# Local attention over five key blocks as one five-block unit, in place of four blocks with a joined corner

## The chip, the cores and the metric

The kernel runs on one core of one Trainium2 chip. The metric is the device time of one execution in microseconds (us); 0.3% of it is 5.4 us.

## The reference

One inference step of a two-layer trunk, for a prompt of 1024 tokens and 8 samples of 4 tokens. Layer 0 has sparse attention with three branches (compressed, selected, local window) beside a state-space scan, layer 1 is gated linear attention. The change lies in the prompt attention of layer 0. What that computes, for one block of 128 queries:

```python
WINDOW = 512; Q_BLOCK = 128; NSA_HEADS = 8; NSA_KV_HEADS = 2; HEAD_DIM = 64
def masked_softmax(s, mask):
    s = jnp.where(mask, s.astype(F32), -jnp.inf)
    m = jnp.max(s, axis=-1, keepdims=True)
    ...
    p = jnp.exp(s - m)
    d = jnp.sum(p, axis=-1, keepdims=True)
    return p / jnp.where(d > 0, d, 1.0)
...
dist = qpos[:, None] - wpos[None, :]
mask_w = (dist >= 0) & (dist < WINDOW) & (wpos >= 0)[None, :]
p_w = masked_softmax(jnp.einsum('bqghd,blgd->bghql', qg, kw) * scale, mask_w)
o_w = jnp.einsum('bghql,blgd->bqghd', p_w.astype(vw.dtype), vw)
g = gates.reshape(b, qb, 3, NSA_KV_HEADS, NSA_HG, 1)
o = g[:, :, 0] * o_c + g[:, :, 1] * o_s + g[:, :, 2] * o_w
```

With 1024 tokens there are 16 blocks to select and 16 are taken, so the selected branch is plain causal attention. In the local branch a query block i sees five key blocks of 128, i-4 to i: of the newest only the keys up to the query (the causal triangle), of the oldest only the keys after it (the other triangle). The two triangles together fill one block exactly.

## The kernel before

The prompt attention is `block_attn_prompt` (L938). Its work is cut into 72 **units** (L924): for each query block i of 0 to 7 one compressed unit (all heads), then four of the selected branch (`br` 0) and four of the local one (`br` 1), one for each head index `hh`. A unit holds two heads, `g` 0 and 1, one for each key-value head. Units are numbered n = 9 i + 0 to 8; the local ones of query block 4 are 41 to 44, those of 5 are 50 to 53, of 6 59 to 62, of 7 68 to 71.

Each unit goes through the same steps:

- `scores` (L1080, TensorE): a mask product (identity by a table of 0 and -1e30, in bf16) opens the last key block, then queries times keys add to it, 128 columns for each key block, up to 512 in one product. Scores lie in PSUM banks 0 to 3. The list `banks` (L963 to L967) gives a unit of up to four key blocks one bank for each head, so that two units fit and take turns (banks 0 and 1, banks 2 and 3); a unit of more than four takes all four banks. `before[n]` is the last unit that used any of the same banks, and `scores(n)` waits (`p_ready`) until that unit's two heads have been exponentiated.
- `head_max` (L1268, VectorE): the negated maximum of each head's row, for two heads one after the other.
- `head_exp` (L1194, ScalarE): the exponential into `p_att`, with the row's sum in a second small instruction.
- `turn` (L1115, TensorE): transposes `p_att` block by block into one of three turning banks (4, 5, 6), in groups of up to four; group number g uses bank 4 + g % 3 and waits until group g-3 was copied out.
- `copy_group` (L1205 on ScalarE, L1285 on VectorE): copies a group into `p_T_att`. The list `engine_of` says which engine does it, 0 for VectorE, 1 for ScalarE; groups alternate by the parity of their number, but for joined units.
- `values` (L1135, TensorE): the transposed probabilities times the values, into bank 7. `turn_coef` (L1126) turns the branch's scale factors, `copy_coef` (ScalarE) and `scale` (VectorE) apply them, GpSimd adds the branches.

TensorE runs, for n from 0 to 71, `scores(n + 1)`, `turn(n)`, `values(n - 1)` (L1174 to L1190); at some n also the coefficients of a finished branch, and eight times a product of a late modulation weight (`mod_job`), which the SP queue loads half by half. VectorE and ScalarE go over the same n, with the maxima or exponentials of unit n+1 between the copies of unit n (L1218, L1321).

**Joined units.** For the local branch of query blocks 4 to 7 (`joined(n)`, 16 units) the kernel computes the oldest key block's scores into columns 384 to 511 (`old_scores`, L1072), VectorE copies them off (`take_old`, L1257), TensorE writes the four newer blocks over the bank, and VectorE puts the old scores where the causal triangle forbids the newest block's (`join`, L1261, a copy by predicate). So a unit has 512 columns and one bank for each head:

```python
joined = lambda n: n < len(units) and units[n][0] == "att" and units[n][2] == 1 and units[n][1] >= WIN // P
counts.append(1 if kind == "cmp" else WIN // P if joined(n) else i + 1 - lo)
if counts[n] > 4:
    banks.append(((0, 1), (2, 3)))
else:
    banks.append((((0,), (1,)), ((2,), (3,)))[small % 2])
```

After the turning VectorE splits the joined block in two (a multiply by the triangle L1291, a subtract L1292), and `values` multiplies the parts by the newest and the oldest block's values (L1149 to L1158). Where the unit ahead by one leaves the banks free (`old_early`), the old scores are computed one unit earlier.

`mm` (L153) issues every matmul, so all of them carry line L154 in the profile; transposes carry their own lines (L1123, L1132).

Of the kernel before, what the change touches and what calls it, by code (L numbers as in the profile page):

```python
# [18 lines left out]
I32 = mybir.dt.int32  # L19
ALU = mybir.AluOpType  # L20
# [3 lines left out]
P = 128  # L24
# [12 lines left out]
H, G, HD = 8, 2, 64  # L37
# [900 lines left out]
def block_attn_prompt(nc, e, A, S):  # L938
# [17 lines left out]
    joined = lambda n: n < len(units) and units[n][0] == "att" and units[n][2] == 1 and units[n][1] >= WIN // P  # L956
    joins = [n for n in range(len(units)) if joined(n)]
    lows, counts, banks, before, small = [], [], [], [], 0
    for n, (kind, i, br, hh) in enumerate(units):
        lo = max(0, i - WIN // P) if br else 0  # L960
        lows.append(lo)
        counts.append(1 if kind == "cmp" else WIN // P if joined(n) else i + 1 - lo)
# [12 lines left out]
    for n, u in enumerate(units):  # L975
        blocks = [(0, g) for g in range(G)] if u[0] == "cmp" else [(b, g) for b in range(counts[n]) for g in range(G)]
        groups[n] = []
        if joined(n):
            blocks = blocks[:6] + [(None, None)] * 2 + blocks[6:]
        for x in range(0, len(blocks), 4):  # L980
            eng = (1, 1, 0)[x // 4] if joined(n) else len(engine_of) % 2
            groups[n].append((len(engine_of), slot % 8, [b for b in blocks[x:x + 4] if b[1] is not None]))
            slot += 1
            engine_of.append(eng)
            totals[eng] += 1
            order_of.append(totals[eng])
# [17 lines left out]
    with ExitStack() as ctx:  # L1004
# [7 lines left out]
        old, old_mask = sb("old_scores", [P, G, P]), sb("old_mask", [P, P])  # L1012
        old_done, old_taken, old_joined, mask_ready = (new_sem(nc, s) for s in ("old_scores_done", "old_scores_taken", "old_scores_joined", "old_mask_ready"))
# [15 lines left out]

        def old_early(n):  # L1030

            return joined(n) and before[n] <= n - 2

        def join_columns(n):

            b = banks[n][0][0]
            return e.ps[:, b:b + 2, WIN - P:WIN]

        with nc.Block() as block:
# [21 lines left out]
            def _(pe):  # L1061
# [10 lines left out]
                def old_scores(n):  # L1072
                    kind, i, br, hh = units[n]
                    pe.wait_ge(p_ready, heads_done[before[n]])
                    for g in range(G):
                        half = slice(g * HD, (g + 1) * HD)
                        last = mm(nc, e.ps[:, banks[n][g][0], WIN - P:WIN], A.QT[half, hh, i * P:(i + 1) * P], A.KT[half, br, lows[n] * P:(lows[n] + 1) * P], True, True)
                    last.then_inc(old_done, 1)

                def scores(n):  # L1080
                    kind, i, br, hh = units[n]
                    if joined(n) and not old_early(n):
                        old_scores(n)
                    elif before[n] is not None:
                        pe.wait_ge(p_ready, heads_done[before[n]])
                    tok = slice(i * P, (i + 1) * P)
                    if joined(n):
                        pe.wait_ge(old_taken, joins.index(n) + 1)
                        for g in range(G):
                            half = slice(g * HD, (g + 1) * HD)  # L1090
                            last = mm(nc, e.ps[:, banks[n][g][0], 0:WIN], A.QT[half, hh, tok], A.KT[half, br, (lows[n] + 1) * P:(i + 1) * P], True, True)
                        last.then_inc(s_done, 1)
                        return
# [8 lines left out]
                    else:  # L1102
                        nb = counts[n]
                        for g in range(G):
                            mm(nc, e.ps[:, banks[n][g][(nb - 1) // 4], (nb - 1) % 4 * P:((nb - 1) % 4 + 1) * P], e.identb, e.B["causal"], True, False)
                        for c in range(-(-nb // 4)):
                            nc_ = min(4, nb - 4 * c)
                            start = (lows[n] + 4 * c) * P
                            masked = (nb - 1) // 4 == c
# [25 lines left out]
                def values(n):  # L1135
# [5 lines left out]
                    for g, s, blocks in groups[n]:  # L1141
# [7 lines left out]
                        if joined(n):  # L1149
                            for x, (b, half) in enumerate(blocks):  # L1150
                                v = (384, 640)[br] + half * HD
                                out = e.ps[half * HD:(half + 1) * HD, bank, hh * P:(hh + 1) * P]
                                last = mm(nc, out, A.kvrow[:, lows[n] + 1 + b, v:v + HD], pT[:, s, x * P:(x + 1) * P], b == 0, False)
                            for half in range(G) if b == counts[n] - 1 else []:
                                v = (384, 640)[br] + half * HD
                                out = e.ps[half * HD:(half + 1) * HD, bank, hh * P:(hh + 1) * P]
                                last = mm(nc, out, A.kvrow[:, lows[n], v:v + HD], pT[:, s, (G + half) * P:(G + half + 1) * P], False, True)
                            continue  # L1158
# [16 lines left out]
                for n in range(len(units)):  # L1175
                    if n + 1 < len(units):
                        scores(n + 1)
                    if old_early(n + 2):
                        old_scores(n + 2)
# [74 lines left out]
            def _(dve):  # L1254
                link = make_link(dve, e.dve_step, e.dve_n)

                def take_old(n):  # L1257
                    dve.wait_ge(old_done, joins.index(n) + 1)
                    nc.vector.tensor_copy(old[:, :, :], join_columns(n)).then_inc(old_taken, 1)

                def join(n):  # L1261
                    x = joins.index(n) + 1
                    dve.wait_ge(mask_ready, 1)
                    dve.wait_ge(old_taken, x)
# [1816 lines left out]
```

## Time and profile before

| | us |
|---|---|
| three runs | 1814.78, 1809.91, 1814.37 |
| median | 1814.37 |
| profiled execution, its own time | 1808.08 |
| its span, first to last instruction | 1806.4 |
| TensorE busy | 1639.4 (91%) |
| VectorE busy | 762.0 (42%) |
| ScalarE busy | 581.8 (32%) |
| GpSimd busy | 362.6 (20%) |
| mean granted TensorE clock | 0.954 of full |

The span is the profiled execution's, and the 1.7 us between it and that execution's own time lie around the first and last instruction. A busy share is a mean over stages; the prompt attention lies at about 345 to 631 us, its query blocks 4 to 7 at about 456 to 631. In rows of the timeline a line stands for a run of like instructions, with its start, its length to the end of the last one, the engine, and in brackets the time that the engine had sat idle before and what released it. A float32 product is recorded as several matmuls, and some records are missing, so counts differ from the program's.

### The profile page before, as it was taken

To read this page: it belongs to the slowest core of one execution; us is meant where nothing else is said; L and a number is where in the kernel's file an instruction comes from. 1 tells how busy PE (TensorE), PEld (TensorE's weight loads), DVE (VectorE), ACT (ScalarE), POOL (GpSimd) and SP (SyncE) were. 2 spreads that over 40 slices of the span, in tenths; PEclk is the share of its full clock that TensorE was granted. 3 is DMA by queue.
4 is the path that set the end of the run, shared out by engine and by line. 5 is a ranking of instruction groups with operands and counts; after the bars stand their busy time and mean duration, and the time that the engine had idled before them with its cause. 6 is when DMAs were issued, how large, how long until landed. Compare 5 with 4: busy or idle time off the path is not lost. (4 is left out here: it accounts for less than half of the span.)

```text
span 1806.4 us, 26667 instructions
## 1 busy us (share of the span) xinstructions
PE 1639.4 (91%) x11237; PEld 1254.1 (69%) x11237; DVE 762.0 (42%) x1278; ACT 581.8 (32%) x1111; POOL 362.6 (20%) x236
## 2 busy tenths in 40 slices
PE   4999898899999899999999867998999989997698
PEld 4345566566666689999887646885999955553475
DVE  3211111366666676630388643324212344444443
ACT  4001111255544552222255432324422302222221
POOL 1111001011000022322488632111121200000231
PEclk9999898899999999999999878998999999998699
DMA  9222263222111011111010280203101120003521
GB/s 334 82 81 47 78 154 94 75 95 95 48 48 49 1 28 47 48 47 41 23 36 24 83 248 36 72 37 88 37 12 36 36 93 1 24 24 106 212 94 64
DMA packets 119676, 129.88 MB, mean 72 GB/s; under 512 B 16728, under 2 KB 91914, under 8 KB 119430
## 3 DMA queue, kind: packets, MB, share of 16 engines
q1 hardware_dynamic: 118950, 127.56, 22.5%
q8 instruction: 89, 1.46, 0.3%
q0 software_dynamic: 608, 0.63, 0.3%
q14 instruction: 29, 0.24, 0.0%
HBM read 107.05 MB, written 23.18 MB: 72 GB/s over the span
## 5 line engine op out<-in xcount | busy, mean ns | idle before, releaser
L154 PE MATMUL banks<-h_T_rest,w_ssd_high 128*128 128x352 f32 x480 | 156.0, 325 | 0.0
L154 PE MATMUL banks<-h_T_high,w_ssd_high 128*128 128x352 f32 x480 | 155.8, 325 | 0.0
L154 PE MATMUL banks<-h_T_high,w_ssd_rest 128*128 128x352 f32 x480 | 155.2, 323 | 0.0
L154 PE MATMUL banks<-w_attn,h_T 128*128 128x408 f32 (+5 forms) x432 | 148.3, 539 | 2.6 <-DVE h_T L570 2.6
L154 PEld LDWEIGHTS banks<-w_attn,h_T 128*128 128x128 f32 (+1 forms) x432 | 74.4, 182 | 74.8 <-issue 52.7
L154 PE MATMUL banks<-w_r,h_T 128*128 128x512 f32 (+1 forms) x320 | 117.8, 555 | 0.0
L1283 DVE TENSOR_REDUCE neg_max_att<-banks 128x1 f32<-128x512 f32 (+7 forms) x128 | 84.4, 669 | 43.8 <-PE banks L154 43.2
L154 PE MATMUL banks<-out_even_w_high,mix_high 128*128 128x512 f32 (+1 forms) x216 | 88.0, 407 | 16.2 <-DVE out_even_w_rest L2209 12.2
L1202 ACT ACTIVATE p_att<-banks,neg_max_att 128x512 f32<-128x512 f32 (+7 forms) x128 | 86.5, 678 | 25.0 <-DVE neg_max_att L1283 23.3
L154 PEld LDWEIGHTS banks<-h_T_high,w_ssd_rest 128*128 128x128 f32 x480 | 90.9, 189 | 0.0
L154 PEld LDWEIGHTS banks<-h_T_high,w_ssd_high 128*128 128x128 f32 x480 | 90.2, 188 | 0.6 <-issue 0.6
L154 PEld LDWEIGHTS banks<-h_T_rest,w_ssd_high 128*128 128x128 f32 x480 | 90.1, 188 | 0.0
L154 PEld LDWEIGHTS banks<-w_r,h_T 128*128 128x128 f32 (+1 forms) x320 | 50.3, 177 | 56.4 <-issue 54.8
L2907 DVE SCALAR_TENSOR_TENSOR gla_state<-gla_state,chunk_decay,banks 128x256 f32<-128x256 f32 x128 | 52.3, 476 | 86.0 <-PE banks L154 85.9
L154 PE MATMUL banks<-out_even_w_rest,mix_high 128*128 128x512 f32 (+1 forms) x216 | 86.8, 402 | 0.0
L154 PE MATMUL banks<-out_even_w_high,mix_rest 128*128 128x512 f32 (+1 forms) x216 | 86.7, 401 | 0.0
L1510 POOL TENSOR_TENSOR w_ssd_rest<-w_ssd,w_ssd_high 128x1024 fp32r<-128x1024 f32 x20 | 56.3, 2814 | 135.7 <-ACT w_ssd_high L1463 135.7
L154 PE MATMUL banks<-w_v_high,h_T_high 128*128 128x256 f32 (+1 forms) x288 | 81.6, 283 | 1.0 <-DVE w_v_rest L2618 1.0
L154 PE MATMUL banks<-w_v_rest,h_T_high 128*128 128x256 f32 (+1 forms) x288 | 81.2, 282 | 0.0
L154 PE MATMUL banks<-w_v_high,h_T_rest 128*128 128x256 f32 (+1 forms) x288 | 80.6, 280 | 0.0
L154 PE MATMUL banks<-k_T,q_T 64*128 64x512 f32 (+3 forms) x384 | 76.3, 499 | 4.4 <-ACT p_att L1202 2.2
L1123 PEld LDWEIGHTS banks<-const_f,p_att 128*128 128x128 f32 x512 | 54.7, 141 | 32.3 <-ACT p_att L1202 16.1
(486 smaller groups left out, 3465.4 us busy)
## 6 DMA issues: line engine op xcount, KB each, us to landing
w_mod_late<-in_w_mod_dram SPq DMA_DIRECT2D x8, 2048.0 KB, 8.0
w_ssd<-in_w_in_even_dram SPq DMA_DIRECT2D x20, 512.0 KB, 3.9
w_mod_rows<-in_w_mod_dram SPq DMA_DIRECT2D x4, 2048.0 KB, 20.8
xin<-in_x_prompt_dram SPq DMA_DIRECT2D x8, 512.0 KB, 8.1
cmp_w<-in_nsa_cmp_w_dram SPq DMA_DIRECT2D x8, 512.0 KB, 7.9
silu_z_T<-in_state_ssd_dram SPq DMA_DIRECT2D x8, 512.0 KB, 4.1
out_dram<-silu_z_T SPq DMA_DIRECT2D x8, 512.0 KB, 3.5
out_even_x_rows<-in_x_prompt_dram SPq DMA_DIRECT2D x8, 512.0 KB, 3.6
```

The source lines that it names most:

```text
L154: return nc.tensor.matmul(out, lhsT, rhs, start=start, stop=stop, skip_group_check=True)
L1123: last = nc.tensor.transpose(e.ps[:, 4 + g % 3, x * P:(x + 1) * P], src, e.ident)
L1202: nc.scalar.activation(p[:, n % 2, g, 0:counts[n] * P], head_scores(n, g), ACT.Exp, bias=neg[:, n % 4, g:g + 1], accum_out=den[:, i % 2, b ...
L1283: nc.vector.tensor_reduce(neg[:, n % 4, g:g + 1], head_scores(n, g), AX.X, ALU.max, negate=True).then_inc(neg_ready, 1)
L1510: nc.gpsimd.tensor_tensor(wlo[:, f % 2, :, :], w[:, f % 2, :, :], whi[:, f % 2, :, :].bitcast(F32), ALU.subtract).then_inc(w_rest, 1)
L2907: nc.vector.scalar_tensor_tensor(S[:, (n + 1) % NS, h, :], S[:, n % NS, h, :], Q.eb[:, h, n:n + 1], e.ps[:, j, x * LV:(x + 1) * LV], ALU.m ...
```

## The change

The joined units are gone. A local unit of query blocks 4 to 7 has five key blocks like any other unit of five: all four score banks, and a second mask product for each head, with the table `e.B["old"]`, that opens the oldest block's columns. Its groups of turnings are 4, 4 and 2 blocks, given to VectorE and ScalarE by parity. `old_scores`, `take_old`, `join`, the split after the turning, the two tiles and the four semaphores for them go. The three turning banks and the order of the loops stay.

```diff
-    joined = lambda n: n < len(units) and units[n][0] == "att" and units[n][2] == 1 and units[n][1] >= WIN // P
...
-        counts.append(1 if kind == "cmp" else WIN // P if joined(n) else i + 1 - lo)
+        counts.append(1 if kind == "cmp" else i + 1 - lo)
...
-        if joined(n):
-            blocks = blocks[:6] + [(None, None)] * 2 + blocks[6:]
         for x in range(0, len(blocks), 4):
-            eng = (1, 1, 0)[x // 4] if joined(n) else len(engine_of) % 2
-            groups[n].append((len(engine_of), slot % 8, [b for b in blocks[x:x + 4] if b[1] is not None]))
+            eng = len(engine_of) % 2
+            groups[n].append((len(engine_of), slot % 8, blocks[x:x + 4]))
...
                 def scores(n):
                     kind, i, br, hh = units[n]
-                    if joined(n) and not old_early(n):
-                        old_scores(n)
-                    elif before[n] is not None:
+                    if before[n] is not None:
                         pe.wait_ge(p_ready, heads_done[before[n]])
                     tok = slice(i * P, (i + 1) * P)
-                    if joined(n):
-                        pe.wait_ge(old_taken, joins.index(n) + 1)
...
-                        last.then_inc(s_done, 1)
-                        return
...
                         for g in range(G):
+                            if br and i >= WIN // P:
+                                mm(nc, e.ps[:, banks[n][g][0], 0:P], e.identb, e.B["old"], True, False)
                             mm(nc, e.ps[:, banks[n][g][(nb - 1) // 4], (nb - 1) % 4 * P:((nb - 1) % 4 + 1) * P], e.identb, e.B["causal"], True, False)
...
-                            masked = (nb - 1) // 4 == c
+                            masked = (nb - 1) // 4 == c or (br and i >= WIN // P and c == 0)
...
             def _(pool):
                 link = make_link(pool, e.pool_step, e.pool_n)
-                nc.gpsimd.tensor_copy(old_mask[:, :], e.B["causal"]).then_inc(mask_ready, 1)
...
                 def head_max(n, g):
                     kind, i, br, hh = units[n]
-                    if joined(n) and g == 0 and not old_early(n):
-                        take_old(n)
                     dve.wait_ge(s_done, n + 1)
-                    if joined(n) and g == 0:
-                        join(n)
...
-                        if x == 0 and old_early(n + 2):
-                            take_old(n + 2)
-                        if x < len(mine) and not joined(n):
-                            copy_group(mine[x], n)
-                    if n >= 0 and joined(n):
-                        copy_group(mine[0], n)
+                        if x < len(mine):
+                            copy_group(mine[x])
```

How this moves instructions. TensorE, query block 4, the two turns of the loop with `turn(41)` and `turn(42)`, before (`k_T,q_T` are scores, `const_f,p_att` turnings, `p_T_att,kv_rows` values, `const_f,o_scaled` turned coefficients):

```order
L154 MATMUL banks<-k_T,q_T 128x512 x2
L154 MATMUL banks<-k_T,q_T 128x128 x2
L1123 MATMUL banks<-const_f,p_att 128x128 x8
L154 MATMUL banks<-p_T_att,kv_rows 64x128 x10
L1132 MATMUL banks<-const_f,o_scaled 128x128 x4
L154 MATMUL banks<-k_T,q_T 128x512 x2
L154 MATMUL banks<-k_T,q_T 128x128 x2
L1123 MATMUL banks<-const_f,p_att 128x128 x8
L154 MATMUL banks<-p_T_att,kv_rows 64x128 x10
```

The same two turns with the change (`const_bf` are the mask products):

```order
L154 MATMUL banks<-const_bf 128x128 x4
L154 MATMUL banks<-k_T,q_T 128x512 x2
L154 MATMUL banks<-k_T,q_T 128x128 x2
L1093 MATMUL banks<-const_f,p_att 128x128 x10
L154 MATMUL banks<-p_T_att,kv_rows 64x128 x10
L1102 MATMUL banks<-const_f,o_scaled 128x128 x4
L154 MATMUL banks<-const_bf 128x128 x4
L154 MATMUL banks<-k_T,q_T 128x512 x2
L154 MATMUL banks<-k_T,q_T 128x128 x2
L1093 MATMUL banks<-const_f,p_att 128x128 x10
```

Each unit has four mask products and ten turnings where it had none and eight; the products of 128 columns were the old scores of a later unit, ahead of time, and are now the fifth block of the unit itself.

VectorE in the same stretch, from the maximum of unit 42 on, before:

```order
L1265 COPY_PREDICATED banks<-old_mask,old_scores 128x2x128
L1283 TENSOR_REDUCE neg_max_att<-banks 128x1
L1259 COPY old_scores<-banks 128x256
L1283 TENSOR_REDUCE neg_max_att<-banks 128x1
L1291 TENSOR_TENSOR p_T_att<-banks,const_f 128x256
L1292 TENSOR_TENSOR p_T_att<-banks,p_T_att 128x256
L1319 TENSOR_TENSOR o_scaled<-banks,coef_T 128x512
```

And with the change:

```order
L1225 TENSOR_REDUCE neg_max_att<-banks 128x1
L1230 COPY p_T_att<-banks 128x512
L1225 TENSOR_REDUCE neg_max_att<-banks 128x1
L1255 TENSOR_TENSOR o_scaled<-banks,coef_T 128x512
```

The copy of the second turning group now stands between the two maxima, and four instructions of 256 columns are gone.

## Rows read from the trace of the kernel before

**Rows 1.** The page: busy time of each engine, share of the span.
```profile
PE 1639.4 (91%) x11237; PEld 1254.1 (69%) x11237; DVE 762.0 (42%) x1278; ACT 581.8 (32%) x1111; POOL 362.6 (20%) x236
```

**Rows 2.** Waits of TensorE, 345 to 632 us: in total, times, longest.
```profile
PE banks L154 <- ACT p_att L1202: 8.3, 11, 1.8
```

**Rows 3.** Windows: length, busy of each engine, granted clock (PEclk), DMA share, GB/s.
```profile
443.00:631.00 188.00, 173.96 (x1912) 126.29 (x1908) 123.60 (x219) 96.77 (x222) 16.98 (x13) 1.00 0.11 35
...
900.00:910.00 10.00, 10.00 (x50) 7.90 (x50) 6.86 (x7) 2.33 (x4) 3.27 (x2) 0.66 0.01 2
```

**Rows 4.** Timeline of TensorE, query block 4: start, length, what, idle before.
```profile
467.22 0.28 PE L154 MATMUL banks<-const_bf 128*128 128x128 bf16 x2
467.44 1.35 PE L154 MATMUL banks<-k_T,q_T 64*128 64x512 f32 x8
468.72 1.31 PE L1123 MATMUL banks<-const_f,p_att 128*128 128x128 f32 x10
469.96 1.31 PE L154 MATMUL banks<-p_T_att,kv_rows 128*64 128x128 f32 x20
472.24 0.49 PE L154 MATMUL banks<-k_T,q_T 64*128 64x128 f32 x4 [0.97 <-ACT p_att L1202]
...
480.68 0.66 PE L1132 MATMUL banks<-const_f,o_scaled 128*128 128x128 f32 x4
481.26 1.35 PE L154 MATMUL banks<-k_T,q_T 64*128 64x512 f32 x8
...
484.81 1.13 PE L154 MATMUL banks<-k_T,q_T 64*128 64x512 f32 x4
485.87 1.09 PE L1123 MATMUL banks<-const_f,p_att 128*128 128x128 f32 x8
...
488.14 0.29 PE L154 MATMUL banks<-const_bf 128*128 128x128 bf16 x2
```

**Rows 5.** Timeline of VectorE and ScalarE in the round from 467.22 us.
```profile
468.83 0.82 DVE L1283 TENSOR_REDUCE neg_max_att<-banks 128x1 f32<-128x640 f32 x1 [3.43 <-PE banks L154]
...
469.85 0.69 DVE L1294 COPY p_T_att<-banks 128x512 f32<-128x512 f32 x1 [0.19 <-PE banks L1123]
...
470.46 0.81 DVE L1283 TENSOR_REDUCE neg_max_att<-banks 128x1 f32<-128x640 f32 x1
...
471.30 0.79 ACT L1202 ACTIVATE p_att<-banks,neg_max_att 128x640 f32<-128x640 f32 x1 [0.26 <-DVE neg_max_att L1283]
```

**Rows 6.** Lines 1265 and 1291: count, ns min/median/max, first and last start.
```profile
L1265 DVE COPY_PREDICATED banks<-old_mask,old_scores x16: 422/433/434, 474.4 to 623.3; 128x256 f32<-128x256 int32 x16
...
L1291 DVE TENSOR_TENSOR p_T_att<-banks,const_f x16: 411/414/426, 480.2 to 627.4; 128x256 f32<-128x256 f32 x16
```

**Rows 7.** Timeline of TensorE, query block 5: starts of four rounds.
```profile
504.08 0.28 PE L154 MATMUL banks<-const_bf 128*128 128x128 bf16 x2
...
509.40 0.28 PE L154 MATMUL banks<-const_bf 128*128 128x128 bf16 x2 [0.63 <-ACT p_att L1202]
...
514.87 0.49 PE L154 MATMUL banks<-k_T,q_T 64*128 64x128 f32 x4 [0.78 <-ACT p_att L1202]
...
531.31 0.28 PE L154 MATMUL banks<-const_bf 128*128 128x128 bf16 x2
```

**Rows 8.** Timeline of TensorE, query blocks 6 and 7.
```profile
558.64 0.49 PE L154 MATMUL banks<-k_T,q_T 64*128 64x128 f32 x4
...
562.99 0.44 PE L1123 MATMUL banks<-const_f,p_att 128*128 128x128 f32 x2 [0.51 <-DVE p_T_att L1294]
...
576.48 0.28 PE L154 MATMUL banks<-const_bf 128*128 128x128 bf16 x2
...
607.67 0.49 PE L154 MATMUL banks<-k_T,q_T 64*128 64x128 f32 x4 [0.48 <-ACT p_att L1202]
...
626.26 1.09 PE L1123 MATMUL banks<-const_f,p_att 128*128 128x128 f32 x8 [0.75 <-ACT p_att L1202]
```

More of the change, by code:

```diff
@@ L954, in block_attn_prompt @@
         closes[at["att", i, 1, HG - 1]] = (i, 2)
-    joined = lambda n: n < len(units) and units[n][0] == "att" and units[n][2] == 1 and units[n][1] >= WIN // P
-    joins = [n for n in range(len(units)) if joined(n)]
     lows, counts, banks, before, small = [], [], [], [], 0
@@ L1011, in block_attn_prompt @@
         wm, mrow = sb("w_mod_late", [P, KD, 512]), sb("mod_rows_late", [P, 2, P])
-        old, old_mask = sb("old_scores", [P, G, P]), sb("old_mask", [P, P])
-        old_done, old_taken, old_joined, mask_ready = (new_sem(nc, s) for s in ("old_scores_done", "old_scores_taken", "old_scores_joined", "old_mask_ready"))
         wm_in, gates_saved = new_sem(nc, "w_mod_late_in"), new_sem(nc, "gates_saved")
@@ L1028, in head_scores @@
             return e.ps[:, b[0]:b[-1] + 1, :].rearrange("p b n -> p (b n)")[:, 0:counts[n] * P]
[L1030 to L1037, printed above, removed]
         with nc.Block() as block:
@@ L1070, in mod_job @@
                         mod_turn(nc, e, mrow, 4 + (g + 1) % 3, 0).then_inc(t_done, 1)
[L1072 to L1078, printed above, removed]
                 def scores(n):
                     kind, i, br, hh = units[n]
-                    if joined(n) and not old_early(n):
-                        old_scores(n)
-                    elif before[n] is not None:
+                    if before[n] is not None:
                         pe.wait_ge(p_ready, heads_done[before[n]])
                     tok = slice(i * P, (i + 1) * P)
-                    if joined(n):
-                        pe.wait_ge(old_taken, joins.index(n) + 1)
-                        for g in range(G):
-                            half = slice(g * HD, (g + 1) * HD)
-                            last = mm(nc, e.ps[:, banks[n][g][0], 0:WIN], A.QT[half, hh, tok], A.KT[half, br, (lows[n] + 1) * P:(i + 1) * P], True, True)
-                        last.then_inc(s_done, 1)
-                        return
                     if kind == "cmp":
@@ L1148, in values @@
                             continue
[L1149 to L1158, printed above, removed]
                         for x, (b, half) in enumerate(blocks):
@@ L1177, in _ @@
                         scores(n + 1)
-                    if old_early(n + 2):
-                        old_scores(n + 2)
                     turn(n, groups[n])
@@ L1255, in _ @@
                 link = make_link(dve, e.dve_step, e.dve_n)
[L1257 to L1264, printed above, removed]
-                    nc.vector.copy_predicated(join_columns(n), old_mask[:, :].bitcast(I32)[:, None, :].broadcast_to([P, G, P]), old[:, :, :]).then_inc(old_joined, 1)
-                    dve.wait_ge(old_joined, x)
                 def head_max(n, g):
                     kind, i, br, hh = units[n]
-                    if joined(n) and g == 0 and not old_early(n):
-                        take_old(n)
                     dve.wait_ge(s_done, n + 1)
-                    if joined(n) and g == 0:
-                        join(n)
                     if kind == "cmp":
@@ L1283, in head_max, with copy_group @@
                         nc.vector.tensor_reduce(neg[:, n % 4, g:g + 1], head_scores(n, g), AX.X, ALU.max, negate=True).then_inc(neg_ready, 1)
-                def copy_group(grp, n):
+                def copy_group(grp):
                     g, s, blocks = grp
                     dve.wait_ge(t_done, g + 1)
-                    if joined(n):
-                        part = lambda x: pT[:, s, x * G * P:(x + 1) * G * P].rearrange("p (g t) -> p g t", g=G)
-                        src = e.ps[:, 4 + g % 3, 0:G * P].rearrange("p (g t) -> p g t", g=G)
-                        link(nc.vector.tensor_tensor(part(0), src, e.F["tri"][:, None, :].broadcast_to([P, G, P]), ALU.mult))
-                        nc.vector.tensor_tensor(part(1), src, part(0), ALU.subtract).then_inc(copied_dve, 1)
-                        return
                     nc.vector.tensor_copy(pT[:, s, 0:len(blocks) * P], e.ps[:, 4 + g % 3, 0:len(blocks) * P]).then_inc(copied_dve, 1)
```

## The prediction

> **What bounds the kernel now.** I read the page's first lines, then the waits of the stage with the change, then TensorE's timeline of that stage in order of time, and last the other engines beside one of its rounds. TensorE is busy 91% of the span and VectorE 42% [rows 1]: work taken off VectorE gains nothing unless TensorE waits for it. The prompt attention runs from about 345 to 631 us, and there TensorE waits mostly for the exponential of ScalarE, 8.3 us in 11 waits [rows 2]. Its clock is granted in full from 443 to 631 us [rows 3].
>
> I call a **round** one turn of TensorE's loop: scores of unit n+1, turnings of unit n, values of unit n-1. In [rows 4] (query block 4) a round begins where a mask or score product follows the values. The round from 467.22 to 472.24 us is an unfused one of five blocks, with all four score banks: masks 0.22 us, scores 1.28, ten turnings 1.24, values about 1.25, together 3.99 or 4.0. It takes 5.02, since 0.97 is waited for ScalarE: both heads of one unit hold banks 0 to 3 until they are exponentiated. [Rows 5] show the chain inside it: the first maximum starts at 468.83, VectorE's copy of the second turning group at 469.85, the second maximum at 470.46, the second exponential at 471.30, and TensorE goes on 0.94 later. The joined units of four blocks take two banks, so the next unit's scores go into the other two: the rounds at 484.81 and 481.26 show no wait, and take 3.33 and 3.55 us. That is the whole matter of this change: 16 units (four heads of query blocks 4 to 7, local branch) move from the second sort of round to the first.
>
> **What goes.** VectorE loses, per unit, a copy, a masked copy, a multiply and a subtract of 256 columns each; the masked copy takes 433 ns and the multiply 414 [rows 6], so about 1.7 us, 27 in all. It gets maxima over 640 columns (0.82) where they were over 512, a fifth less of which is 0.66 at the least, and one or two plain turning copies of up to 0.69 [rows 5]: some 18 us come back, 9 are saved. I cost this at nothing gained: VectorE's sum isn't what ends a round. The work that it no longer has lay beside TensorE's turnings and values, and the chain of maxima and exponentials is as long without it. TensorE loses the pair of old scores ahead of time and gets the same pair as the fifth block, so nothing either. At the first joined unit of each query block it waited for VectorE's copy of the old scores; those waits go, and lie in the old rounds that I subtract. GpSimd loses one copy of a mask at the stage's start, and the SP queue nothing; the late weight loads on it are waited for as before, with more time ahead of them.
>
> **What comes.** One more pair of mask products per unit, ahead of the scores, 0.22 (467.22 to 467.44); two more turnings, 0.22 (1.31 for ten and 1.09 for eight in [rows 4]); and the wait for the banks. A plain round has 4.20 of TensorE work then (3.99 and 0.22, against 3.33 to 3.55 now).
>
> **The round's length.** The mask pair lies ahead of the scores, thus on the chain: 5.02 + 0.22 = 5.24. That holds where the turned unit's groups go to ScalarE, VectorE, ScalarE, as at 467.22. Where they go VectorE first, the second maximum needn't wait for the second turning group. With six blocks such a round took 5.32 (504.08 to 509.40) and the other kind 5.47 (509.40 to 514.87) [rows 7], 0.15 less; so 5.09. Which kind it is follows from the parity of the group's number, counted by the change's plain alternation: turned units 40, 43, 49, 52, 59, 60 and 70 are VectorE first. TensorE's own work decides where it is more: coefficient turnings add 0.58 (480.68 to 481.26), each block above five in the turned or the summed unit 0.22, as it brings two products of 0.11.
>
> Rounds in order, the four of each query block that follow its first local scores (the ends of blocks 6 and 7 in [rows 8]):
> - query block 4: 5.09 + 5.24 + 5.24 + 5.09 = 20.66, now 472.24 to 488.14 = 15.90: +4.76;
> - block 5: the same 20.66 (its heaviest round has 5.0 of work), now 514.87 to 531.31 = 16.44: +4.22;
> - block 6: 5.40 (seven blocks turned and seven summed, 5.08, and 0.32 for a turning bank; now 0.51 at 562.99, with a masked copy of 0.43 ahead of VectorE's copy that goes, and a maximum longer by 0.16) + 5.22 (work with coefficients) + 5.09 + 5.24 = 20.95, now 558.64 to 576.48 = 17.84: +3.11;
> - block 7: 5.52 (eight and eight) + 5.44 (eight summed, coefficients) + 5.24 + 5.09 = 21.29, now 607.67 to 626.26 = 18.59: +2.70.
>
> After each four, one more set of turnings (in block 7 that of the last unit) has ten in place of eight: 4 times 0.22, +0.88. **Sum +15.7 us.** Nothing behind it can absorb this: the next stage starts on a barrier after the last output of this one, and of its loads only the first weights are issued here, long before they are used. What could: a wait on a transfer with its own clock, and there is none across the barrier.
>
> **Bounds.** The chain with two mask pairs is not in the trace. Below it is TensorE's work alone, if ScalarE were never late: by the same list 4.20 for each plain round, 4.78 with coefficients, 4.64 where six blocks are turned and summed, 5.00 where six are summed with coefficients; with the round after, blocks 4 to 7 come to +1.7, +1.8, +1.4 and +1.0, +5.9 in all. Above it is a chain half a microsecond longer, as where a turning bank came free 0.51 late beside a 7-block unit (562.99) [rows 8]; 16 times that is +8, +24 in all. I take 5.24 and 5.09, since [rows 4] and [rows 7] show the same code with the same tile sizes, one mask pair apart.
>
> **Rule against row.** The trace shows a wait of 0.97 in a round without a second set of banks, and none in steady rounds with one [rows 4]. Of another kernel the Trainium skill (TensorE: Matmul & The Clock Gate, HAM oscillation) says that double-buffering PSUM after its loop had been reordered gave no further gain. By it the lost banks cost nothing and the sum would be the +5.9 of the lower bound; by the row it is +15.7. I go by the row.
>
> **Base.** The profiled execution took 1808.1 us (span 1806.4), the three runs 1809.9, 1814.4 and 1814.8, median 1814.4. The profiled one lies 6.3 under the median; the middle of the four is 1812.1. So 1812.1 + 15.7 = **1827.8 us**. About 0.3% (5.4 us) is what a measurement of this kernel can tell from no change.
>
> **Rivals.**
> - A, as above, +15.7: 86%.
> - B, TensorE-bound rounds: the chain hides under turnings and values, +5.9, 1818.0. For it: VectorE is relieved. Against: the 5-block rounds had no joined work on VectorE and still waited. It decides if the second exponential ends within 2.5 us of the last score. 5%. It is also what the skill's rule above would make of this kernel.
> - C, not slower: **the clock drops behind the stage are given back.** At 900 to 910 us the mean grant is 0.66, which costs 10 times 0.34, 3.4 us [rows 3]. All later work is moved by 15 us; if four such drops no longer occurred, 13.6 us return, +2.1, 1814.2, no change that can be told. Three give back 10.2, +5.5, and are the point from which it decides; one drop more or less is as likely to cost as to give. 3%.
> - D, the clock falls in the stage: at 1.2 GHz the 4.20 of work would double, +4.2 for each of 16 rounds, up to +67 on top, 1895. Against it, the grant is 1.00 over waits of the same size [rows 3]. 3%. The Trainium skill (same page, "A second HAM failure mode: psum-queue depth-cycling") tells of a kernel whose small waits on banks made the clock swing; by this it would be D, and the trace so far speaks against it.
> - E, a longer chain, up to +24, 1836: VectorE's copies queue behind maxima that wait for scores. 3%.
> - That the change doesn't do what it says: the order shows four mask products and ten turnings per unit, so none.
>
> **How the numbers follow.** A's own range is 1808.1 + 15.7 - 3.4 = 1820.4 to 1814.8 + 15.7 + 3.4 = 1833.9, a clock drop either way; half of B and of E widen it to 1819 to 1835. Slower by over 0.3%: A, D, E and half of B, with a little taken off for drops, 0.93; the same: C, the other half of B, 0.06; faster 0.01.
>
> **What would show it.** Right: the stage's end, 631 us now, near 647; the four rounds of block 4 at 5.1 to 5.3 us with a wait of 0.4 to 1.0 for the exponential in each; waits of TensorE for ScalarE up from 8.3 to some 17 us; VectorE busy some 9 us less; clock 1.00 throughout. Wrong: rounds of 4.2 us (B), a grant under 1.00 between 470 and 640 us (D), rounds over 5.5 (E), or a stage longer by 16 in a total that isn't (C).

## The result, and the profile after

| | before | after |
|---|---|---|
| median of 7 runs each, us | 1809.91 (1805.97 to 1814.78) | 1822.72 (1818.23 to 1825.1) |
| ratio, 95% interval | | 1.0066 [1.005, 1.0083] |
| profiled execution, us (span) | 1808.1 (1806.4) | 1822.8 (1821.2) |
| TensorE's mean granted clock | 0.954 | 0.951 |

The changed kernel is slower by 0.66%, 12.8 us between the medians, against the 15.7 of the prediction's sum. The busy times of its page:

```profile
PE 1650.1 (91%) x11333; PEld 1260.8 (69%) x11333; DVE 754.6 (41%) x1236; ACT 582.7 (32%) x1105; POOL 362.4 (20%) x235
```

VectorE lost 7.4 us of work (762.0 in [rows 1]) and the kernel is slower all the same. TensorE's waits between 345 and 650 us (total, times, longest) tell where to look; [rows 2] had 8.3 us in 11 waits:

```profile
PE banks L154 <- ACT p_att L1160: 16.2, 22, 1.8
```

TensorE's timeline of the changed kernel, round starts of query block 4 with one whole round (start, duration, engine, line, operation, tiles, count, and in brackets the wait ahead and who ended it), to be read beside [rows 4]:

```profile
475.90 0.40 PE L154 MATMUL banks<-const_bf 128*128 128x128 bf16 x4 [0.97 <-ACT p_att L1160]
476.23 1.35 PE L154 MATMUL banks<-k_T,q_T 64*128 64x512 f32 x8
477.51 1.31 PE L1093 MATMUL banks<-const_f,p_att 128*128 128x128 f32 x10
478.75 1.31 PE L154 MATMUL banks<-p_T_att,kv_rows 128*64 128x128 f32 x20
480.84 0.40 PE L154 MATMUL banks<-const_bf 128*128 128x128 bf16 x4 [0.78 <-ACT p_att L1160]
...
485.98 0.40 PE L154 MATMUL banks<-const_bf 128*128 128x128 bf16 x4 [0.39 <-ACT p_att L1160]
...
491.11 0.40 PE L154 MATMUL banks<-const_bf 128*128 128x128 bf16 x4 [0.97 <-ACT p_att L1160]
...
496.05 0.28 PE L154 MATMUL banks<-const_bf 128*128 128x128 bf16 x2 [0.78 <-ACT p_att L1160]
```

The differences of these starts are the rounds: 4.94, 5.14, 5.13 and 4.94, each ended by a wait for the exponential (the bracket of the next start). Before, the four took 4.78, 4.24, 3.55 and 3.33, with no such wait. Four mask products now stand ahead of the scores and ten turnings in place of eight. Blocks 5 to 7, where the four rounds begin and end, with the slow scores at 603.08 that the text comes to below:

```profile
523.01 0.40 PE L154 MATMUL banks<-const_bf 128*128 128x128 bf16 x4 [0.78 <-ACT p_att L1160]
...
543.16 0.28 PE L154 MATMUL banks<-const_bf 128*128 128x128 bf16 x2 [0.78 <-ACT p_att L1160]
...
570.70 0.40 PE L154 MATMUL banks<-const_bf 128*128 128x128 bf16 x4
...
591.04 0.28 PE L154 MATMUL banks<-const_bf 128*128 128x128 bf16 x2 [0.97 <-ACT p_att L1160]
...
603.08 3.68 PE L154 MATMUL banks<-k_T,q_T 64*128 64x512 f32 x8
...
624.15 0.40 PE L154 MATMUL banks<-const_bf 128*128 128x128 bf16 x4 [0.48 <-ACT p_att L1160]
...
644.87 1.31 PE L1093 MATMUL banks<-const_f,p_att 128*128 128x128 f32 x10 [0.78 <-ACT p_att L1160]
```

| four rounds of block | before | predicted | after | added |
|---|---|---|---|---|
| 4 | 15.90 | 20.66 | 20.15 | 4.25 |
| 5 | 16.44 | 20.66 | 20.15 | 3.71 |
| 6 | 17.84 | 20.95 | 20.34 | 2.50 |
| 7 | 18.59 | 21.29 | 20.72 | 2.13 |

The sum is 12.59. The round after block 4 is 0.22 longer too (3.71 against 3.49); with 0.22 for each block it is **13.5 us**, the last 0.22 of which lies behind the stretch defined next.

For the comparisons below I use one **stretch**: from the start of block 4's first round with the change to the turnings of the last unit. Before it is 472.24 to 626.26, 154.02 us; after, 475.90 to 644.87, 168.97, +14.95. Of that 1.69 is a clock drop in a round that the change doesn't touch: eight score products at 603.08 took 3.68 us, where the same eight take 1.99 elsewhere. Without it the stretch is 167.28, **+13.26**.

Windows of the changed kernel (start and end, length, busy time and count of PE, PEld, DVE, ACT and POOL, granted clock, DMA share, GB/s):

```profile
345.00:363.00 18.00, 17.36 (x98) 10.97 (x96) 7.82 (x24) 7.62 (x30) 0.00 (x0) 0.50 0.60 179
...
443.00:600.00 157.00, 143.50 (x1614) 105.34 (x1614) 90.12 (x141) 74.57 (x171) 12.71 (x10) 1.00 0.14 48
600.00:610.00 10.00, 7.71 (x54) 4.28 (x50) 6.68 (x11) 5.07 (x10) 2.53 (x2) 0.83 0.00 0
610.00:647.00 37.00, 34.09 (x356) 25.62 (x353) 20.43 (x30) 19.97 (x41) 1.27 (x1) 1.00 0.01 2
...
880.87:998.87 118.00, 112.87 (x798) 98.41 (x797) 84.81 (x83) 56.35 (x74) 89.07 (x43) 1.00 0.09 28
```

The first of these windows in the kernel before:

```profile
345.00:363.00 18.00, 16.28 (x136) 11.00 (x140) 9.24 (x28) 8.55 (x35) 0.94 (x1) 0.74 0.60 183
```

Through all changed rounds the grant is 1.00 (2.4 GHz). From 345 to 363 us it is 0.50 (1.2 GHz), where it was 0.74 on average before; the changed rounds begin 3.66 us later (475.90 against 472.24), and this precedes the first changed product. And the drop that [rows 3] show at 900 to 910 us is absent: behind the stretch the profile is 3.8 us shorter (1821.2 - 644.87 = 1176.3 against 1180.1). So one profile's +14.8 us of span is 14.95 + 3.66 - 3.8. Neither of the last two belongs to the change: of the kernels below, e8 has the change and shows 0.78 and 0.66 in these two windows, like the kernel before, and e7 hasn't and shows 0.50 and 1.00. Only the +13.26 lies in rounds that the change altered.

### The profile page after: what moved, and what is told of

It reads as the page before. It is cut to its first block and busy times, and to the rows that moved or that the text cites. A ratio compares the mean times of both kernels' runs of the same rounds, so it can differ in the third digit from the quotient of the medians.

```text
span 1821.2 us, 26782 instructions
## 1 busy us (share of the span) xinstructions
PE 1650.1 (91%) x11333; PEld 1260.8 (69%) x11333; DVE 754.6 (41%) x1236; ACT 582.7 (32%) x1105; POOL 362.4 (20%) x235
## 3 DMA queue, kind: packets, MB, share of 16 engines
q8 instruction: 90, 1.47, 0.3%
## 5 line engine op out<-in xcount | busy, mean ns | idle before, releaser
L1225 DVE TENSOR_REDUCE neg_max_att<-banks 128x1 f32<-128x640 f32 (+7 forms) x128 | 89.0, 702 | 78.1 <-PE banks L154 77.8
L1160 ACT ACTIVATE p_att<-banks,neg_max_att 128x640 f32<-128x640 f32 (+7 forms) x128 | 89.6, 703 | 28.0 <-DVE neg_max_att L1225 26.4
L1093 PE MATMUL banks<-const_f,p_att 128*128 128x128 f32 x544 | 77.9, 284 | 3.2 <-ACT p_att L1160 1.6
L1093 PEld LDWEIGHTS banks<-const_f,p_att 128*128 128x128 f32 x544 | 58.6, 142 | 29.8 <-ACT p_att L1160 12.0
```

Of the source, the lines that this page charges most:

```text
L1093: last = nc.tensor.transpose(e.ps[:, 4 + g % 3, x * P:(x + 1) * P], src, e.ident)
L1160: nc.scalar.activation(p[:, n % 2, g, 0:counts[n] * P], head_scores(n, g), ACT.Exp, bias=neg[:, n % 4, g:g + 1], accum_out=den[:, i % 2, b ...
L1225: nc.vector.tensor_reduce(neg[:, n % 4, g:g + 1], head_scores(n, g), AX.X, ALU.max, negate=True).then_inc(neg_ready, 1)
```

## The experiments

All times are medians with the ratio to the kernel before on the same chip (1810.98 us beside e1 to e4; 1809.83 beside e5 to e8). Single drops of the clock make a whole run uncertain by some 3 us, so the verdict on small terms is read from rounds and the stretch.

**e1_no_old_mask: is the second mask on the chain?**

```diff
 for g in range(G):
-    if br and i >= WIN // P:
-        mm(nc, e.ps[:, banks[n][g][0], 0:P], e.identb, e.B["old"], True, False)
...
-masked = (nb - 1) // 4 == c or (br and i >= WIN // P and c == 0)
+masked = (nb - 1) // 4 == c
```

> The changed kernel without the mask product of the oldest block, so that the local branch of query blocks 4 to 7 also weighs the keys that lie just outside the window (left out: that mask). Measured on the stretch from the first product of the first local unit of query block 4 to the turning of the last unit (168.97 us in the changed kernel, 1.7 of it one clock drop). Theory, the mask pair lies on the chain that sets the round: every waiting round 0.12 us shorter (5.14 and 4.94 become 5.02 and 4.82), and the work-bound rounds too, 16 times 0.12 = 1.9 us less, stretch 165.3 without the clock drop. Rival, the mask pair lies under the wait: waits grow by 0.12 each, rounds and stretch unchanged within 0.3 us (167.3). In whole runs both are below what can be told (0.1%).

Measured: 1825.69 us, ratio 1.008 [1.0062, 1.0099]; the time of a whole execution can't show so little. Its timeline of TensorE can:

```profile
478.27 0.28 PE L154 MATMUL banks<-const_bf 128*128 128x128 bf16 x2 [0.97 <-ACT p_att L1158]
...
483.10 0.28 PE L154 MATMUL banks<-const_bf 128*128 128x128 bf16 x2 [0.78 <-ACT p_att L1158]
...
488.12 0.29 PE L154 MATMUL banks<-const_bf 128*128 128x128 bf16 x2 [0.38 <-ACT p_att L1158]
```

The rounds are 4.83, 5.02, 5.03 and 4.83, each 0.11 shorter, and the waits (0.97, 0.78, 0.38) are those of the change: nothing of the gain was swallowed by them. The stretch is 165.52, shorter by 1.76 = 16 times 0.11. So the mask pair is on the chain, at 0.11.

**e2_joined_one_set: the old code, with the banks taken away alone**

```diff
             banks.append(((0, 1), (2, 3)))
+        elif joined(n) or (kind == "cmp" and i > WIN // P):
+            banks.append(((0,), (1,)))
         else:
```

> The kernel before, joined units and all, but every joined unit and the compressed unit behind them on score banks 0 and 1, so that no unit has a second set (banks 2 and 3 idle there). Theory, the banks are the price: each round waits for the exponentials of the unit just scored, and its old scores' copy waits too; rounds of 5.0 to 5.4 us in place of 3.3 to 4.8, the four of block 4 20 to 21.5 us in place of 15.90, the stretch 14 to 18 us longer than 154.0, the whole time 1824 to 1829 beside 1810 (+0.8 to +1.0%). Rival, the cost of the change is its extra TensorE work (masks, turnings) and the banks are covered: then this kernel has none of that work, and is longer only by the old copies' waits, 0.5 for each of 12 more units, 6 us at most (+0.3%).

Measured: 1827.3 us, 1.0092 [1.0075, 1.0109]; stretch 173.75, +19.73, more than expected. TensorE's waits from 443 to 650 us, then its timeline and VectorE's in one round:

```profile
PE banks L154 <- ACT p_att L1204: 14.8, 21, 1.8
PE banks L154 <- DVE old_scores L1261: 11.6, 16, 1.4
```

```profile
486.68 0.49 PE L154 MATMUL banks<-k_T,q_T 64*128 64x128 f32 x4 [0.16 <-ACT p_att L1204]
487.24 0.69 DVE L1321 TENSOR_TENSOR o_scaled<-banks,coef_T 128x512 f32<-128x512 f32 x1 [0.98 <-ACT coef_T L1218]
487.85 0.41 DVE L1261 COPY old_scores<-banks 128x256 f32<-128x256 f32 x1
...
492.46 0.49 PE L154 MATMUL banks<-k_T,q_T 64*128 64x128 f32 x4 [0.75 <-ACT p_att L1204]
```

No mask pair and no turning was added, yet the joined rounds of block 4 grew to 5.42, 5.16, 5.78 and 5.16. Losing the second bank set is enough by itself to make such rounds. It is not a price for the change, though: with one set the old scores can't be computed a unit ahead, so TensorE also waits for their copy, in 16 waits (11.6 us) where the kernel before had four (2.1 us). In the round shown that copy stands behind VectorE's scaling, and that behind ScalarE's copy of the coefficients (0.98). Of the +19.73, the listed waits explain 9.5 by that copy and 6.5 by the exponential (14.8 against 8.3). The changed kernel has only the second of these. On one set the joined form is the worse one.

**e3_change_heads_first: is it the order of the evacuation?** In every round whose banks are waited for, both maxima and exponentials (here "heads") go ahead of the turning copies; only where a unit has four groups the copy of its first group stays ahead, as its turning bank is used again for the fourth.

```diff
+def heads_first(n):
+    return 0 <= n < len(units) - 2 and before[n + 2] == n + 1
...
+if heads_first(n):
+    early = [grp for grp in mine if len(groups[n]) > 3 and grp[0] == groups[n][0][0]]
+    return [("copy", grp) for grp in early] + [("head", h) for h in heads] + [("copy", grp) for grp in mine if grp not in early]
...
+for what, v in steps(n, 1, heads):
+    copy_group(v) if what == "copy" else head_exp(n + 1, v)
```

> The changed kernel with another order on VectorE and ScalarE in rounds whose next scores need the banks of the unit just scored: both maxima, both exponentials, and the turning copies after them (where a unit has four groups, the first group's copy stays ahead). Theory, the chain of maxima and exponentials with the copies between them sets the round: first maximum 1.73 us after the round's start, second exponential at about 3.45 in place of 4.2, so rounds of 4.4 us where they were 5.14 and 4.94, near TensorE's own 4.1; eleven such rounds in local units give 7 us, selected ones 2 to 5 more: 1811 to 1816 beside 1822.7. Rival, the copies aren't on the chain, ScalarE's exponentials alone are the limit: rounds as before within 0.1, no change. Second rival, the late copies hold up the turning banks and the values: rounds of 5 us and more with waits for the copies in place of the exponential.

Measured: 1817.44 us, 1.0038 [1.0022, 1.0053]; stretch 161.12. Plain local rounds fell from 5.14 or 4.94 to 4.30: the chain's second half was VectorE's and ScalarE's copies standing between the heads, as the change's own rows of VectorE and ScalarE in the round at 485.98 show:

```profile
487.70 0.82 DVE L1225 TENSOR_REDUCE neg_max_att<-banks 128x1 f32<-128x640 f32 x1 [0.51 <-PE banks L154]
488.71 0.69 DVE L1230 COPY p_T_att<-banks 128x512 f32<-128x512 f32 x1 [0.19 <-PE banks L1093]
489.32 0.81 DVE L1225 TENSOR_REDUCE neg_max_att<-banks 128x1 f32<-128x640 f32 x1
490.17 0.79 ACT L1160 ACTIVATE p_att<-banks,neg_max_att 128x640 f32<-128x640 f32 x1 [0.26 <-DVE neg_max_att L1225]
```

The second maximum starts at 489.32, though its scores were there well before; it waits for VectorE itself. The total gained less than expected, because copies that came late cost elsewhere. e3, TensorE and ScalarE:

```profile
482.17 0.63 PE L1118 MATMUL banks<-const_f,o_scaled 128*128 128x128 f32 x4 [0.70 <-ACT p_T_att L1182]
...
601.06 1.07 ACT L1182 COPY p_T_att<-banks 128x512 f32<-128x512 f32 x2
...
601.78 0.63 PE L1118 MATMUL banks<-const_f,o_scaled 128*128 128x128 f32 x4 [2.39 <-ACT p_T_att L1182]
```

Coefficient turnings use a turning bank too and now wait for ScalarE's late copy, 0.70 and in one round 2.39 us.

**e4_before_heads_first: the same order in the old kernel.** The same edit on the kernel before, on VectorE only for units that aren't joined.

> The kernel before with the same order (joined rounds left as they are). Only its rounds with all four banks can gain: TensorE waits 8.3 us for the exponential there. Theory: half to two thirds of it goes, 4 to 6 us, 1804 to 1806 beside 1810 (0.2 to 0.35%), rounds of five and six blocks from 5.02, 5.32 and 5.47 to 4.4 to 4.8. Rival: no change, or slower by waits for turning banks.

Measured: 1807.91 us, 0.9991 [0.9969, 1.0012], no difference; the 4 to 6 us expected didn't come. Rounds of scores, turnings and values in three groups gained (5.02 to 4.18, 5.32 to 4.73), but rounds that ask for one more turning bank lost as much or more: for a modulation product (5.86 to 6.63), for a unit's fourth group (5.96 to 6.48), for coefficients (6.59 to 8.10). The new waits for ScalarE's late copies are those of e3: 3.3 us in two waits ahead of coefficient turnings, 1.0 in two ahead of other products. A clock drop lies in this profile too (eight score products took 3.12 at 601.66).

**e5_change_busy_vector: is VectorE's saved work worth anything?**

```diff
+if n >= 0 and units[n][0] == "att" and units[n][2] == 1 and units[n][1] >= WIN // P:
+    for x in range(4):
+        link(nc.vector.tensor_tensor(spare[:, :], spare[:, :], e.kf[:, 0:2 * P], ALU.mult))
```

> The changed kernel with four multiplications of 256 columns of a spare tile added on VectorE behind the turning copies of each of the 16 local units that were joined before, linked one after the other: about the work that the change took off VectorE (each 0.35 to 0.45 us, 1.4 to 1.8 per unit, 22 to 29 us in all), and nothing else. Theory, VectorE's sum doesn't end a round, so the work that went was worth nothing: rounds of 5.14 and 4.94 stay within 0.1 us, the stretch within 1 us (167.3 without clock drops), the whole time as the changed kernel, 1820 to 1825. Rival, VectorE's relief made the change cheaper than it would have been: rounds longer by half a microsecond and more, the stretch by 8 us and more, 1830 and up.

Measured: 1823.22 us, 1.0065 [1.0045, 1.0085]. VectorE has 26.6 us more to do (781.2) than the change has. A piece of its timeline, VectorE's and TensorE's rows:

```profile
487.64 1.80 DVE L1269 TENSOR_TENSOR spare<-spare,const_f 128x256 f32<-128x256 f32 x4
488.70 0.40 PE L154 MATMUL banks<-const_bf 128*128 128x128 bf16 x4 [0.39 <-ACT p_att L1161]
```

The rounds are 4.95, 5.13, 5.14 and 4.94, and the stretch without the same drop is 167.42, +0.14 over the change. The multiplications fill time in which VectorE waited for scores; ending at 489.44, they are done before the next maximum, at 490.43. So the 7.4 us that the change took off VectorE's sum were worth nothing by themselves. The place matters, not the sum: in e2 VectorE's copy of the old scores stood on the chain, and TensorE waited 11.6 us for it.

**e6_before_two_turnings: what are the two turnings worth?** Two more turnings, read by nobody, in each joined unit of the old kernel.

```diff
+for x in range(2, 4) if joined(n) and len(blocks) == 2 and blocks[0][0] == counts[n] - 1 else []:
+    last = nc.tensor.transpose(e.ps[:, 4 + g % 3, x * P:(x + 1) * P], src, e.ident)
```

> The kernel before with two more turnings per joined unit, into the free half of its third group's bank, read by nobody. Theory, the joined rounds are bound by TensorE's own work, so each of the 16 sets of turnings adds its 0.22: rounds of 3.33 and 3.55 become 3.55 and 3.77, the stretch from 154.0 to 157.4, the whole time up by 3.5 us (0.2%, at the edge of what can be told). Rival, something else sets them (the chain of exponentials): rounds and stretch unchanged.

Measured: 1813.9 us, 1.0026 [1.0006, 1.0045]. Timeline of TensorE:

```profile
484.93 1.13 PE L154 MATMUL banks<-k_T,q_T 64*128 64x512 f32 x4
...
486.92 0.38 PE L1125 MATMUL banks<-const_f,p_att 128*128 128x128 f32 x2
...
590.59 3.12 PE L154 MATMUL banks<-k_T,q_T 64*128 64x512 f32 x8
```

Rounds of block 4 were 4.24, 3.55 and 3.33 and are 4.45, 3.76 and 3.55. The stretch is 158.68 and, without a drop of 1.64 at 590.59 like the one in the changed kernel, 157.04: +3.0. As the old code can have such a drop in the same round, the one at 603.08 isn't put down to the change.

**e7 and e8: heads first only where no copy is owed.** A unit's first groups are *owed* where more than three sets of turnings (its own, coefficients, sums, modulation) share the three banks. Heads go first only where at most one group is owed and ScalarE copies it, and that copy stays ahead.

```diff
+def owed(n):
+    extra = len(fins[n]) + (n == SAMPLES_AT) + ((2 if jobs[n] in (3, 5) else 1) if n in jobs else 0)
+    return groups[n][0:max(0, len(groups[n]) + extra - 3)]
...
+return 0 <= n < len(units) - 2 and before[n + 2] == n + 1 and all(engine_of[grp[0]] == 1 for grp in owed(n)) and len(owed(n)) < 2
```

> The kernel before with maxima and exponentials ahead of the turning copies in fewer rounds than in the last such run: only where the next scores need the banks of the unit just scored, and where no turning bank is taken a second time in the round, or the one copy that it waits for is ScalarE's, which then stays ahead. Theory, the waits of 0.7, 0.9 and 2.4 us for late copies that the first try brought are gone and its shorter rounds stay (4.2 for 5.02, 4.75 for 5.32 and 5.47, two eight-block rounds 0.5 shorter): 4 to 5 us less than the kernel before, 1805 to 1807 beside 1810.5 (0.2 to 0.28%). Rival, the copies are missed elsewhere (values, modulation products) and less than 2 us are left, nothing that can be told.

> The same order in the changed kernel. Theory: local rounds of 4.3 us as in the last such run, coefficient rounds of 4.9 to 5.1 in place of 5.3, and no wait of 2.4: the stretch 157 to 160 us without clock drops, the whole time 1808 to 1812, level with the kernel before within 0.2%. Then the chain behind the banks, not the banks alone, is what the change costs, and the rest (masks and turnings) is 3 to 5 us of TensorE's work. Rival: the stretch stays at 161 and over.

Measured: e7, the old code, 1802.66 us, **0.9958 [0.994, 0.9976]: faster than both kernels**, by 7.2 us where 4 to 5 were expected. e8, the change, 1809.05 us, 0.999 [0.9971, 1.0008], level with the kernel before. TensorE's waits from 443 to 647 us, of e7 and of e8, then e8's round starts (`PEld` is the loading of weights into TensorE):

```profile
PE banks L154 <- ACT p_att L1223: 3.7, 5, 1.5
```

```profile
PE banks L154 <- ACT p_att L1181: 3.7, 5, 1.5
```

```profile
470.89 0.40 PE L154 MATMUL banks<-const_bf 128*128 128x128 bf16 x4
...
475.19 0.23 PEld L154 LDWEIGHTS banks<-const_bf 128*128 128x128 bf16 x4 [0.38 <-ACT p_att L1181]
475.19 0.40 PE L154 MATMUL banks<-const_bf 128*128 128x128 bf16 x4
...
479.78 0.39 PE L154 MATMUL banks<-const_bf 128*128 128x128 bf16 x4
...
484.06 0.40 PE L154 MATMUL banks<-const_bf 128*128 128x128 bf16 x4
```

The rounds are 4.30, 4.59, 4.28, and no product's row lists a wait ahead: the 22 waits of the change became 5. A little of the chain is left all the same. A plain round's own work is 4.10 (the 3.99 of the prediction's unfused round and 0.11 for the second mask pair), 0.20 less than 4.30, and the weight load that opens the round had waited 0.38 for the exponential. The chain in e7's round from 468.71 to 472.90 (VectorE, ScalarE, TensorE) shows how:

```profile
470.32 1.56 DVE L1300 TENSOR_REDUCE neg_max_att<-banks 128x1 f32<-128x640 f32 x2 [3.71 <-PE banks L154]
471.18 0.80 ACT L1223 ACTIVATE p_att<-banks,neg_max_att 128x640 f32<-128x640 f32 x1 [2.07 <-DVE neg_max_att L1300]
471.97 0.79 ACT L1223 ACTIVATE p_att<-banks,neg_max_att 128x640 f32<-128x640 f32 x1
472.74 0.86 ACT L1229 COPY p_T_att<-banks 128x512 f32<-128x512 f32 x2
472.90 0.49 PE L154 MATMUL banks<-k_T,q_T 64*128 64x128 f32 x4
```

Two maxima and two exponentials run without a gap, and TensorE goes on as the second ends; the round is 4.19 instead of 5.02. The stretches are 150.99 in e7 (-3.03 against before; another 1.47 is gained ahead of it) and 157.00 in e8. They differ by 6.0, the medians by 6.4.

## Why the prediction held, and what it had too large

- **Direction and cause.** The prediction's 16 units did move from rounds that don't wait to rounds that do, with waits of 0.39 to 0.97 for the exponential in block 4, 16.2 us in 22 waits against "some 17", and the clock at 1.00. The stage ended near 647. e2 shows that taking the bank set alone from the old code makes such rounds, and e3 and e8 that the chain behind the banks is what they wait for.
- **VectorE costed at nothing.** Right, by e5: 26.6 us put into its idle time moved the stretch by 0.14.
- **The mask pair on the chain.** The mechanism is right by e1, the size is not. I took 0.22 for the added pair; a row of four mask products takes 0.33 to the next row (475.90 to 476.23), where two take 0.22, so two more cost 0.11. That is 16 times 0.11, 1.76 us of the 2.2 by which the sum was too large (15.7 against 13.5). I had read 0.22 from a pair that runs alone and added it unchanged.
- **The turning bank in block 6.** The wait of 0.32 came, at 0.28 to 0.30. The changed kernel's timeline of TensorE, products and weight loads (`PEld`), from that round to the next:

```profile
572.31 2.03 PE L1093 MATMUL banks<-const_f,p_att 128*128 128x128 f32 x14
573.90 0.20 PEld L1093 LDWEIGHTS banks<-const_f,p_att 128*128 128x128 f32 x2 [0.30 <-DVE p_T_att L1230]
574.27 1.75 PE L154 MATMUL banks<-p_T_att,kv_rows 128*64 128x128 f32 x28
575.95 0.40 PE L154 MATMUL banks<-const_bf 128*128 128x128 bf16 x4
```

  The products' row lists no wait, but the load of the last two turnings waited 0.30 for VectorE's copy. The fourteen turnings take 1.96 to the next row, where ten take 1.24 and four more at 0.11 would make 1.68. The round is 5.25 (570.70 to 575.95): 4.97 of work and 0.28 of wait. The prediction had 5.08 and 0.32, and the 0.11 between 5.08 and 4.97 is the mask pair again.
- **What else was too large.** VectorE-first rounds are 0.19 to 0.20 shorter than ScalarE-first ones, not 0.15. The coefficient turnings in blocks 6 and 7 take 0.49 (580.48 to 580.97), not the 0.58 of the row that the prediction used. With the mask pairs at 0.11 the four blocks' rounds come within 0.2 of the prediction each, 0.4 in all.
- **The base.** Of the 5.1 us between 1827.8 and the measured 1822.72, the sum has 2.9 (15.7 against 12.8) and the base 2.2: the prediction started from 1812.1, the middle of four runs, and the median of seven is 1809.91.
- **Rival B**, TensorE-bound rounds, is out for this order of the work only: with the heads ahead of the copies (e8) it nearly comes true. The stretch is then 6.0 longer than that of the same order on the old code (e7), against the +5.9 that the prediction worked out for work alone. The two numbers agree by chance: the 5.9 had the mask pair at 0.22, and e8's plain rounds still hold 0.20 of wait each.
- **Rival C**, drops given back, happened to the size of one: 3.8 us behind the stretch, with 3.66 lost ahead of it and 1.69 inside. That the two profiles' spans differ by about the sum (+14.8 against +15.7) is therefore luck; the rounds show 13.3 to 13.5, and the medians 12.8.
- **Rival D**: one drop fell into the stage, in a round of the selected branch behind a wait of 1.83. The same round in e6, with the old code, had one behind the same wait (590.37), and before, e1 and e2 have the wait without a drop. So a link to that wait isn't excluded, but it isn't the change's. The prediction's D was a clock lost in each of the changed rounds; there it never fell. The swing that the Trainium skill (TensorE: Matmul & The Clock Gate, A second HAM failure mode: psum-queue depth-cycling) tells of in another kernel, with small waits between groups of products, is not seen in the changed rounds: those of block 4 have waits of 0.39 to 0.97 us each, at a grant of 1.00.

**Where the +13.26 lies.** Masks 1.8 (e1). The turnings cost 3.0 where nothing waits (e6). The rest, 8.5, is what is left for the wait for the one set of banks, less the four waits for the old scores' copy (2.1) that went with the joined units. With the heads ahead, e8 against e7 leaves 6.0 - 1.8 - 3.0 = 1.2, about the size of the 0.20 left in each of its eight plain rounds. The split has an order in it: in the changed kernel's waiting rounds the added turnings run beside the chain and cost nothing of their own, so taking them out of the change alone might give less than 3.0. The share of the banks would then be larger. That wasn't run.

The Trainium skill (TensorE: Matmul & The Clock Gate, HAM oscillation) reports no further gain from double-buffering PSUM in a kernel whose loop had been reordered. In this case the rows decide against it, as the prediction did: in the order as it stood, the second set was worth some 8.5 us. What it is worth depends on the order here too, though it is another kind of order, that of the instructions that empty the banks: with the heads ahead 1.2 us are left.

Open: e7 is 7.2 us faster in its medians, and its rows account for 4.5; the other 2.7 is within the spread of the runs, and its cause is not shown.

## What to carry to other kernels

A second set of accumulation banks hides the latency of the chain that empties the first; before giving it up (or adding one), look at what stands in that chain, since the order of that chain mattered here as much as the bank set did: heads first took 10.3 us off the changed kernel's stretch (167.28 to 157.00), and the bank set's share was some 8.5. An engine at 42% can set the length of every round by the order of its instructions, and still give nothing back for 27 us of its work. Moving maxima and exponentials ahead pays only in the rounds where the copies behind them aren't owed to a bank that is used again: in the old kernel, done everywhere it gave nothing (e4), done where free 0.4% (e7).

## What the runs showed of the hardware

- A second pair of mask products behind the first costs 0.11 us: four take 0.33 to the next row, two 0.22. A row's time to the next isn't proportional to its count.
- In four kernels (the change, e4, e5, e6) eight score products took 3.1 to 3.7 us instead of 1.99 once in the profiled execution, between 590 and 606 us, and in the other six never. In the six kernels that give TensorE the same work in the same order up to 472 us (before, the change, e1, e2, e5, e6) the grant from 345 to 363 us lay between 0.50 and 0.80. So a drop of the clock comes and goes where TensorE's work is the same; one profile of each kernel can't tell whether it goes by kernel or by execution.
- 26.6 us of additional VectorE work in its idle time moved a stretch of 167 us by 0.14.
- A weight load waited 0.38 us (e8 at 475.19) and 0.30 us (the changed kernel at 573.90), and the rows of the products list no wait there, while the rounds are 0.20 and 0.28 longer than their work.
